# Seven of the eight feed-forward half-stages of a decoder layer as Strassen products

## The chip, the cores and the metric

The program runs on one core of one Trainium2 chip, in float32. Its engines are TensorE (PE in the rows; PEld is its weight load), VectorE (DVE), ScalarE (ACT), GpSimd (POOL) and SyncE (SP, which only issues loads and stores). The metric is the device time of one execution in microseconds, lower is better. The tolerance asks for nearly full float32 precision.

## The reference

One decoder layer for a prompt of 1024 tokens and 8 samples of 4 tokens, which share the weights: T = 1056 tokens in all, model width 1024, feed-forward width 4096. What is changed is the last line before the final norm:

```python
hp = hp + mixer_merge(att_o, ret_o, gr, ret_gn_g[l], ret_gn_b[l], w_out[l])
hp = hp + cross_attend(rms_norm(hp, g_xattn[l]), mk, mv, w_xq[l], w_xo[l])
hp = hp + sqrelu_mlp(rms_norm(hp, g_mlp[l]), w_up[l], w_down[l])

def sqrelu_mlp(xn, w_up, w_down):
    return jnp.square(jax.nn.relu(xn @ w_up)) @ w_down
```

The sample group goes through the same lines, and a final RMSNorm gives y.

## The kernel before

Activations lie transposed: 8 blocks of 128 features on the partitions, 1056 tokens along the free axis (`hT` is the residual). Every large product takes three matmuls in TensorE's float32r format: each operand is split in a high part (a rounding copy on ScalarE) and a low part (value minus high part, on VectorE), and hi·hi, lo·hi and hi·lo are summed in PSUM.

The weights come in *units* of 128 output features (1024 x 128, 512 KB, in two `raw` buffers loaded by SyncE). `split_hi` writes `whi` on ScalarE, `split_lo` writes `wlo` on VectorE, one unit ahead. A unit is three *chunks* of 352 tokens; `product` does a chunk as 8 k-blocks of three matmuls of 352 columns in one PSUM bank, in all 24 matmuls.

The feed-forward stage is four blocks of 1024 hidden features. Each has an up half-stage (8 units over `xhi`, `xlo`) and a down half-stage (8 units over `yhi`, `ylo`), so there are 8 half-stages of 576 matmuls. The operand of the up half-stage is the residual times the norm's gains; 1/rms of a token enters after the product, when VectorE makes `relu` from PSUM (L2417), and ScalarE squares it. The down half-stage adds PSUM into `hT` (L1903). GpSimd sums the squares for the norms (`squares`, L620 and L622); TensorE sums them over partitions (`norm_sum`), ScalarE takes the root, VectorE the reciprocal (`invert`).

Ahead of the feed-forward stage stand eight units of W_xo for the last chunk of tokens alone (`U_XB`, below *last-chunk units* 0 to 7): 24 matmuls each, after which VectorE adds to `hT` (L2392) and makes the low part of the next operand block (L1878).

There is no scheduler. Each engine works through a stream written out by hand, in order, and semaphore waits alone tie the streams together; an engine that waits holds up all that stands behind.

## Time and profile before

| | |
|---|---|
| three timed runs | 1514.53, 1516.85, 1517.3 us; median 1516.85 |
| profiled execution | span 1515.3 us |
| TensorE | busy 1491.6 us (98%), 9763 matmuls |
| VectorE | 657.5 us (43%) |
| ScalarE | 436.2 us (29%) |
| GpSimd | 251.8 us (17%) |
| feed-forward stage | from 763.7 us on |
| loads | 115.45 MB in all, about 46 GB/s in the feed-forward stage |

The span is first instruction to last of the one execution that was recorded. The records of TensorE overlap, since its matmuls are pipelined: the time that one costs is the distance between starts, not the length of its record. "L359" is line 359 of the kernel before.

### The profile page before, as it was taken

How to read it: one execution, taken by the hardware profiler on the slowest of the kernel's cores; microseconds unless marked ns; L12 is line 12 of the kernel's file. 1: busy time of each engine (PE TensorE's matmuls, PEld its weight loads, DVE VectorE, ACT ScalarE, POOL GpSimd, SP SyncE). 2: the span in 40 equal slices, each digit the busy share in tenths (PEclk: the TensorE clock that was granted, in tenths of full speed). 3: DMA queues.
4: the chain of work that ended last, by engine and by line, in shares of the span. 5: the costliest groups of instructions: out<-in, count | busy, mean ns of one | idle time of the engine just before them, and what ended most of it. 6: DMA issues, size and time to landing. Idle time of an engine off the chain costs nothing.

```text
span 1515.3 us, 24462 instructions
## 1 busy us (share of the span) xinstructions
PE 1491.6 (98%) x9763; PEld 1424.8 (94%) x9763; DVE 657.5 (43%) x1239; ACT 436.2 (29%) x833; POOL 251.8 (17%) x264
## 2 busy tenths in 40 slices
PE   7999999999999999999999999999999999999998
PEld 7999888888899988888999999999999999999998
DVE  5544876476654533442663322343223332233223
ACT  6422333244312322431443200332103320133112
POOL 1200111343465000235620000000000000000243
PEclk9999999999999999999999999999999999999999
DMA  7763111123322200366321111111111111111102
GB/s 221 213 194 95 42 30 29 56 60 100 102 58 79 67 24 25 123 212 200 120 64 47 42 56 42 42 42 56 42 43 55 42 43 55 42 43 47 50 28 115
DMA packets 153555, 115.45 MB, mean 76 GB/s; under 512 B 13680, under 2 KB 142896, under 8 KB 153200
## 3 DMA queue, kind: packets, MB, share of 16 engines
q1 hardware_dynamic: 142736, 79.11, 17.7%
q0 software_dynamic: 8544, 30.97, 6.0%
q10 hardware_dynamic: 2192, 4.20, 0.8%
q8 instruction: 59, 0.97, 0.3%
q14 instruction: 24, 0.20, 0.0%
HBM read 101.13 MB, written 14.16 MB: 76 GB/s over the span
## 4 chain that ended last, share of the span: by engine, by line
PE 92%; DVE 3%; issue 2%; POOL 1%; ACT 1%; DMA 1%; POOLq 0%; SPq 0%; ACTq 0%; DVEq 0%
PE ps L359 27%; PE ps L360 26%; PE ps L361 26%; PE ps L1258 4%; PE ps L1647 2%; PE ps L1665 2%; PE ps L1348 1%; PE ps L1374 1%; PE ps L1756 1%; DVE wlo L344 1%; PE ps L1769 0%; DVE state L2142 0%; POOL zb L695 0%; ACT whi L339 0%; DVE ylo L1878 0%
## 5 line engine op out<-in xcount | busy, mean ns | idle before, releaser
L359 PE MATMUL ps<-xhi,whi 128*128 128x352 f32 x1392 | 456.9, 328 | 8.0 <-DVE xlo L1936 3.5
L360 PE MATMUL ps<-xlo,whi 128*128 128x352 f32 x1392 | 448.0, 322 | 0.0
L361 PE MATMUL ps<-xhi,wlo 128*128 128x352 f32 x1392 | 448.0, 322 | 0.0
L359 PE MATMUL ps<-yhi,whi 128*128 128x352 f32 x1136 | 371.7, 327 | 0.6 <-DVE wlo L344 0.6
L361 PE MATMUL ps<-yhi,wlo 128*128 128x352 f32 x1136 | 364.4, 321 | 0.0
L360 PE MATMUL ps<-ylo,whi 128*128 128x352 f32 x1136 | 364.3, 321 | 0.0
L359 PEld LDWEIGHTS ps<-xhi,whi 128*128 128x128 f32 x1392 | 262.9, 189 | 17.1 <-issue 8.3
L360 PEld LDWEIGHTS ps<-xlo,whi 128*128 128x128 f32 x1392 | 262.9, 189 | 0.1
L361 PEld LDWEIGHTS ps<-xhi,wlo 128*128 128x128 f32 x1392 | 262.5, 189 | 0.0
L339 ACT ACTIVATE whi<-raw 128x1024 fp32r<-128x1024 f32 x130 | 137.2, 1055 | 370.6 <-PE ps L361 350.8
L359 PEld LDWEIGHTS ps<-yhi,whi 128*128 128x128 f32 x1136 | 213.1, 188 | 4.4 <-DVE wlo L344 2.1
L360 PEld LDWEIGHTS ps<-ylo,whi 128*128 128x128 f32 x1136 | 213.7, 188 | 1.5 <-issue 1.2
L361 PEld LDWEIGHTS ps<-yhi,wlo 128*128 128x128 f32 x1136 | 213.0, 188 | 0.0
L344 DVE TENSOR_TENSOR wlo<-raw,whi 128x1024 fp32r<-128x1024 f32 x130 | 166.9, 1284 | 70.9 <-ACT whi L339 70.9
L1903 DVE TENSOR_TENSOR hT<-ps,hT 128x352 f32 (+1 forms) x108 | 56.4, 523 | 253.9 <-PE ps L361 253.9
L2417 DVE SCALAR_TENSOR_TENSOR relu<-ps,rstd 128x352 f32<-128x352 f32 x96 | 50.3, 524 | 177.1 <-PE ps L361 175.8
L617 POOL TENSOR_TENSOR ss<-hT 128x528 f32<-128x528 f32 (+1 forms) x7 | 6.5, 946 | 654.4 <-DVE hT L1903 653.1
L1185 ACT ACTIVATE hsq<-relu 128x352 f32<-128x352 f32 x96 | 47.8, 498 | 229.9 <-DVE relu L2417 229.9
L620 POOL TENSOR_TENSOR sq<-hT 128x352 f32<-128x352 f32 (+1 forms) x51 | 65.2, 1279 | 97.4 <-issue 59.7
L622 POOL TENSOR_TENSOR ss<-ss,sq 128x352 f32<-128x352 f32 (+1 forms) x51 | 68.9, 1352 | 4.0
L2409 DVE TENSOR_TENSOR ylo<-hsq,yhi 128x352 f32 (+1 forms) x96 | 50.4, 525 | 31.8 <-ACT yhi L822 16.2
L822 ACT ACTIVATE yhi<-hsq 128x352 f32 (+1 forms) x96 | 47.8, 498 | 10.2 <-ACT hsq L1185 0.8
(274 smaller groups left out, 1311.1 us busy)
## 6 DMA issues: line engine op xcount, KB each, us to landing
raw<-in_w_up SPq DMA_DIRECT2D x32, 512.0 KB
raw<-in_w_down SPq DMA_DIRECT2D x32, 512.0 KB
raw<-in_w_xo SPq DMA_DIRECT2D x16, 512.0 KB
kx<-in_cache_mem_k POOLq DMA_DIRECT2D x16, 512.0 KB, 5.2
raw<-in_w_in SPq DMA_DIRECT2D x14, 512.0 KB
spill<-hT POOLq DMA_DIRECT2D x8, 528.0 KB, 6.9
xin<-in_x_prompt SPq DMA_DIRECT2D x8, 512.0 KB, 8.0
raw<-in_w_xk SPq DMA_DIRECT2D x8, 512.0 KB
```

Source lines behind the costliest of these rows:

```text
L339: act.activation(whi[:, q], raw_of(u, q), ACT.Copy).then_inc(s_whi, 1)
L344: dve.tensor_tensor(wlo[:, q], raw_of(u, q), whi[:, q].bitcast(F32), ALU.subtract).then_inc(s_wlo, 1)
L359: pe.matmul(out, whi[:, q, k, :], x1, start=k == 0, stop=False)
L360: pe.matmul(out, whi[:, q, k, :], x2, start=False, stop=False)
L361: mm = pe.matmul(out, wlo[:, q, k, :], x1, start=False, stop=k == KB - 1)
L620: st.did(pool.tensor_tensor(sq[:, 0:b - a], h, h, ALU.mult))
L622: last = pool.tensor_tensor(ss[:, a:b], ss[:, a:b], sq[:, 0:b - a], ALU.add)
L822: return act.activation(out, in_, ACT.Copy)
L1258: return pe.transpose(out, in_, ident[0:n, 0:n])
L1903: return dve.tensor_tensor(chunk(hT, u - m0, c), ps[:, (q + c) % 2, 0:CW], chunk(hT, u - m0, c), ALU.add)
L2409: dve.tensor_tensor(chunk(ylo, u - u0 + q, c), hsq[:, (q + c) % 2, :], chunk(yhi, u - u0 + q, c).bitcast(F32), ALU.subtract).then_inc(s_hl ...
L2417: dve.scalar_tensor_tensor(relu[:, (q + c) % 2, :], ps[:, gemm_bank(u + q, q, c), 0:CW], 0.0, rstd[:, c * CW:(c + 1) * CW], ALU.max, ALU.m ...
```

## The change

Seven half-stages (all but the last down half-stage) are computed as one level of Strassen's method in Winograd's form. With X the token operand and W the weights, both are cut in two along the contraction (512 features each); W is cut in two along the output features and X along the tokens (528 each). Seven products of half size replace eight:

- A *phase* is a half-stage: 7 products (`i` = 0 to 6) of 4 *jobs* each (`p`, 128 output features). A job is two PSUM banks of 264 tokens, 4 k-blocks, three matmuls: 24 matmuls of 264 columns. 28 jobs a phase, in the order of `JOBS`.
- Four of the token operands are sums. GpSimd makes them (`x_sum`, in two halves `g` of 1056 elements), each from the one before; ScalarE and VectorE split all seven (`operand_hi`, `operand_lo`), double-buffered in `tops`.
- Four weight operands are sums. They are made in place in the loaded piece (512 x 128, 256 KB) by a load issued by GpSimd that adds (`w_sum`), once the piece's split for the earlier product has been made. The chain of pieces is product 0, 2, 3, 6 and product 4, 5. Plain loads of 12 pieces a phase come from SyncE.
- `weight_hi` and `weight_lo` run three jobs ahead of TensorE (four slots).
- After a job VectorE adds the two banks to running sums (`job_evacuate`): none, one or two such steps a job. Job results of product 0 are copied by ScalarE; product 1 accumulates on top of product 0 in PSUM.
- In up phases ScalarE makes relu and square in place (`hidden`), 16 cells of 528 a phase. In down phases GpSimd adds the shared sums into `hT`, 12 adds of 528.
- The norm's 1/rms is now applied to the operand itself (`x_normed` on VectorE) before the products. Chunks 0 and 1 are normed inside the last-chunk units, chunk 2 after job 3.
- The last down half-stage stays as 8 units (`U_D`), with hidden values split by `last_hi` and `last_lo`.

Where VectorE stands at the end of the attention part: last-chunk units 0 and 1, before (`hT<-ps,hT` is a unit's evacuation, `wlo<-raw,whi` the weight split of the next unit).

```order
L344 TENSOR_TENSOR wlo<-raw,whi 128x1024
L2392 TENSOR_TENSOR hT<-ps,hT 128x352
L344 TENSOR_TENSOR wlo<-raw,whi 128x1024
L1878 SCALAR_TENSOR_TENSOR xlo<-hT,gains,xhi 128x1056
L2392 TENSOR_TENSOR hT<-ps,hT 128x352
L387 UNCONDITIONAL_BRANCH
L387 ISA
L344 TENSOR_TENSOR wlo<-raw,whi 128x1024
```

The same place now, to the evacuation of unit 5.

```order
L358 TENSOR_TENSOR wlo<-raw,whi 128x1024
L2737 TENSOR_TENSOR hT<-ps,hT 128x352
L358 TENSOR_TENSOR wlo<-raw,whi 128x1024
L2737 TENSOR_TENSOR hT<-ps,hT 128x352
L2166 RECIPROCAL rstd<-rstd 128x352 x2
L358 TENSOR_TENSOR wlo<-raw,whi 128x1024
L2737 TENSOR_TENSOR hT<-ps,hT 128x352
L2667 SCALAR_TENSOR_TENSOR xn<-hT,gains,rstd 128x704 x4
L358 TENSOR_TENSOR wlo<-raw,whi 128x1024
L2737 TENSOR_TENSOR hT<-ps,hT 128x352
L358 TENSOR_TENSOR wlo<-raw,whi 128x1024
L2737 TENSOR_TENSOR hT<-ps,hT 128x352
```

Two reciprocals now stand between the evacuation of unit 1 and the weight split for unit 3, and four norm steps of 704 elements between unit 2's evacuation and the split for unit 4.

GpSimd, before: from the last squares of the last-chunk units straight on to the squares of the last half-stage (`ss` is the sum of squares, `sq` the squares).

```order
L620 TENSOR_TENSOR sq<-hT 128x352
L622 TENSOR_TENSOR ss<-ss,sq 128x352
L617 TENSOR_TENSOR ss<-hT 128x528 x2
L620 TENSOR_TENSOR sq<-hT 128x528
L622 TENSOR_TENSOR ss<-ss,sq 128x528
```

GpSimd now, a stretch of a down phase: `wraw<-in_w_down` are the adding loads, `ch<-ch` operand sums, `hT<-hT,vsum` residual adds.

```order
L961 DMA wraw<-in_w_down 128x4x128 x3
L1000 TENSOR_TENSOR hT<-hT,vsum_124 128x528
L987 TENSOR_TENSOR ch<-ch 128x2x528
L961 DMA wraw<-in_w_down 128x4x128
L1000 TENSOR_TENSOR hT<-hT,vsum_125 128x528
L987 TENSOR_TENSOR ch<-ch 128x2x528
L961 DMA wraw<-in_w_down 128x4x128
L1000 TENSOR_TENSOR hT<-hT,vsum_126 128x528
L961 DMA wraw<-in_w_down 128x4x128
L1000 TENSOR_TENSOR hT<-hT,vsum_127 128x528
L1003 TENSOR_TENSOR hT<-hT,vsum_124 128x528
```

Where GpSimd had nothing to do, it now has loads, operand sums and residual adds in one stream; residual adds stand between the adding loads and the operand sums of product 5.

VectorE at the beginning of the last down half-stage, before: the last hidden rows (`relu`, `ylo`), then weight splits and evacuations by units.

```order
L2409 ISA
L2409 TENSOR_TENSOR ylo<-hsq,yhi 128x352
L387 REGISTER_ALU
L387 COMPARE_AND_BRANCH
L344 TENSOR_TENSOR wlo<-raw,whi 128x1024
L1903 TENSOR_TENSOR hT<-ps,hT 128x352 x3
L344 TENSOR_TENSOR wlo<-raw,whi 128x1024
L1903 TENSOR_TENSOR hT<-ps,hT 128x352 x3
```

The same place now: `ch<-ps,ch` are the evacuations of the last jobs, `yhi<-ch,xhi` low parts of hidden values, `wlo<-raw,whi` the weight split of the half-stage's first units.

```order
L2676 TENSOR_TENSOR wlo<-wraw,whi 128x512
L2729 TENSOR_TENSOR yhi<-ch,xhi 128x528
L2679 TENSOR_TENSOR ch<-ps,ch 128x528
L2729 TENSOR_TENSOR yhi<-ch,xhi 128x528 x2
L2679 TENSOR_TENSOR ch<-ps,ch 128x528
L2729 TENSOR_TENSOR yhi<-ch,xhi 128x528 x2
L358 TENSOR_TENSOR wlo<-raw,whi 128x1024
L2679 TENSOR_TENSOR ch<-ps,ch 128x528
L2729 TENSOR_TENSOR yhi<-ch,xhi 128x528 x2
L2679 TENSOR_TENSOR ch<-ps,ch 128x528
L2729 TENSOR_TENSOR yhi<-ch,xhi 128x528 x2
L358 TENSOR_TENSOR wlo<-raw,whi 128x1024
```

The first unit's weight split stands ahead of the evacuations of the last two jobs.

The core of the diff:

```diff
-U_MLP = U_XB + 8
-U_END = U_MLP + FC * 16
+U_D = U_XB + 8
...
+PHASES = 2 * FC - 1
+HT, QT = T // 2, T // 4
+KH = KB // 2
+JOBS = [(0, 0), (0, 1), (0, 2), (1, 0), (0, 3), (1, 1), (1, 2), (1, 3)] + [(i, p) for i in range(2, 7) for p in range(KH)]
+N_JOB = len(JOBS)
+N_ALL = PHASES * N_JOB
+PAIR_BANK = (2, 0, 6, 4)
 
 
...
+            def w_sum(ph, i, p):
+
+                j = {2: 0, 3: 2, 5: 4, 6: 3}[i]
+                pool.wait_ge(s_jlo, J_FROM + job_at(ph, j, p) + 1)
+                m, k = {2: (KH + p, 0), 3: (KH + p, 1), 5: (KH + p, 0), 6: (p, 1)}[i]
+                pool.dma_start(w_slot(i, p), w_from(ph, m, k), accum_op=ALU.add).then_inc(w_ready(ph, i, p)[0], 16)
...
+            def x_sum(ph, i, g):
+
+                up = ph % 2 == 0
+                b = xn if up else ch
...
+                    x, y, op = quarter(b, 1, 1, g), quarter(b, 0, 1, g), ALU.subtract
...
+                pool.tensor_tensor(operand(ph, i, g), x, y, op).then_inc(s_tadd, 1)
+
+            SUM_AT = {1: (2, 0), 2: (2, 1), 7: (3, 0), 8: (3, 1), 11: (4, 0), 12: (4, 1), 15: (5, 0), 16: (5, 1)}
+            for ph in range(PHASES):
+                for r in range(N_JOB):
+                    if r in SUM_AT:
+                        x_sum(ph, *SUM_AT[r])
+                    for i, r0 in ((2, 0), (3, 6), (6, 10), (5, 14)):
+                        if r0 <= r < r0 + KH:
+                            w_sum(ph, i, r - r0)
+                    if ph % 2 and 14 <= r < 18:
+                        p = r - 14
+                        pool.wait_ge(s_jev, evacuated(ph, 3, p))
+                        pool.tensor_tensor(hT[:, KH + p, 0:HT], hT[:, KH + p, 0:HT], vsum[p][:], ALU.add).then_inc(s_hadd, 1)
+                    if ph % 2 and 18 <= r < 22:
+                        p = r - 18
+                        pool.tensor_tensor(hT[:, KH + p, HT:T], hT[:, KH + p, HT:T], vsum[p][:], ALU.add).then_inc(s_hadd, 1)
...
+                        p = r - 22
+                        pool.wait_ge(s_jev, evacuated(ph, 5, p))
+                        pool.tensor_tensor(hT[:, p, HT:T], hT[:, p, HT:T], usum[:, p, :], ALU.subtract).then_inc(s_hadd, 1)
...
+            def operand_hi(ph, i, g):
+
+                n = 7 * ph + i
+                if n > 1:
+                    act.wait_ge(s_job, jobs_done(*divmod(n - 2, 7)))
...
+                copy(split_of(ph, i, 0)[:, 2 * g:2 * g + 2, :], operand(ph, i, g)).then_inc(s_thi, 1)
...
+            def weight_hi(j):
+
+                ph, r = divmod(j, N_JOB)
+                wait(act, s_job, j - 3)
+                act.wait_ge(*w_ready(ph, *JOBS[r]))
+                copy(w_split(whi, j), w_slot(*JOBS[r])).then_inc(s_jhi, 1)
...
+            for m in range(8):
+                if m < 7:
+                    split_hi(act, U_XB + m + 1, 1 - m % 2)
+                if m == 1:
+                    act.wait_ge(s_ev, chunks_before(U_XO))
+                    norm_root(0)
+                    norm_root(1)
+                if m in (4, 5):
+                    operand_hi(0, 0, m - 4)
...
+            for j in range(N_ALL + 1):
+                ph, r = divmod(j, N_JOB)
+                if j > 0:
+                    i, p = JOBS[(j - 1) % N_JOB]
+                    f = (j - 1) // N_JOB
+                    if i == 0:
+                        act.wait_ge(s_job, j)
+                        copy(two(usum[:, p, :]) if f % 2 else cell(ch, 0, 1, p), pair_out(p)).then_inc(s_uc, 1)
+                    if i == 1 and f % 2 == 0:
+                        act.wait_ge(s_job, j)
+                        hidden(f // 2, 1, p, pair_out(p), s_c11)
+                if split_at(j) is not None:
+                    operand_hi(*split_at(j))
+                if j == 3:
+                    norm_root(2)
+                if j + 3 < N_ALL:
+                    weight_hi(j + 3)
+                final = ph >= PHASES - 1 and (r > 24 or ph == PHASES)
+                if not final and j > 1:
...
+                if final:
+                    if r == 25:
+                        hidden_of(j - 2)
+                    p = r - 25 if ph < PHASES else 3
+                    last_hi(5, p)
+                    hidden_of(j - 1)
+                    last_hi(6, p)
+                    if r == 26:
+                        act.wait_ge(s_job, N_ALL - 2)
+                        split_hi(act, U_D, 0)
+            act.wait_ge(s_job, N_ALL)
...
-                    units(u0, 8, xhi, xlo, ready=lambda k: pe.wait_ge(s_lo, KB + 3 + k), before=lambda c: norm_sum(3) if c == 1 else None)
...
-                units(u0 + 8, 8 if f < FC - 1 else 6, yhi, ylo, before=lambda c: pe.wait_ge(s_hlo, 24 * f + 21 + c + 1))
...
+                if m == 1:
+                    norm_sum(3, range(2))
+
+            for j in range(N_ALL):
+                ph, r = divmod(j, N_JOB)
+                i, p = JOBS[r]
+                if j == 3:
+                    norm_sum(3, range(2, NCH))
+                if j == 4:
...
+                if i == 0 and ph > 0:
+                    pe.wait_ge(s_jev, evacuated(ph - 1, 6, p))
+                if i == 1:
+                    pe.wait_ge(s_uc, UC_FROM + KH * ph + p + 1)
+                if i == 2 and ph % 2 == 0:
+                    pe.wait_ge(s_c11, C11_FROM + KH * (ph // 2) + p + 1)
+                elif i > 1:
+                    pe.wait_ge(s_jev, evacuated(ph, i - 1, p))
+                pe.wait_ge(s_jlo, J_FROM + j + 1)
+                hi, lo = split_of(ph, i, 0), split_of(ph, i, 1)
+                for c in range(2):
+                    out = ps[:, PAIR_BANK[p] + c, 0:QT]
+                    for k in range(KH):
+                        if p == 0 and c == 0 and k % 2 == 0:
+                            pe.wait_ge(s_tlo, split_count(ph, i, k // 2))
+                        x1, x2 = hi[:, k, c * QT:(c + 1) * QT], lo[:, k, c * QT:(c + 1) * QT]
+                        pe.matmul(out, w_split(whi, j)[:, k, :], x1, start=k == 0 and i != 1, stop=False, skip_group_check=True)
+                        pe.matmul(out, w_split(whi, j)[:, k, :], x2, start=False, stop=False, skip_group_check=True)
+                        mm = pe.matmul(out, w_split(wlo, j)[:, k, :], x1, start=False, stop=k == KH - 1, skip_group_check=True)
+                mm.then_inc(s_job, 1)
...
+            pe.wait_ge(s_jev, evacuated(PHASES - 1, 6, 1))
+            units(U_D, 6, xhi, yhi, before=lambda c: pe.wait_ge(s_fhl, FHL_FROM + (KB if c == 0 else 2 * KB)))
...
+            def x_normed(k, a, b):
+                dve.scalar_tensor_tensor(xn[:, k, a:b], hT[:, k, a:b], gains[:, G_MLP, k:k + 1], rstd[:, a:b], ALU.mult, ALU.mult).then_inc(s_xn, 1)
...
+            def weight_lo(j):
+                dve.wait_ge(s_jhi, J_FROM + j + 1)
+                dve.tensor_tensor(w_split(wlo, j), w_slot(*JOBS[j % N_JOB]), w_split(whi, j).bitcast(F32), ALU.subtract).then_inc(s_jlo, 1)
+
+            def into(dst, x, y, op):
+                dve.tensor_tensor(dst, x, y, op).then_inc(s_jev, 1)
...
+                h11, h12, h21, h22 = (cell(hT, k, h, p) for k in range(2) for h in range(2))
+                u, v = two(usum[:, p, :]), two(vsum[p][:])
+                adds = HADD_FROM + 12 * (ph // 2)
+                if i == 1:
+                    into(h11, out, h11, ALU.add)
+                if i == 2:
+                    into(v, out, u, ALU.add)
+                if i == 3:
+                    into(v, out, v, ALU.subtract)
+                    into(u, out, u, ALU.subtract)
+                if i == 4:
+                    dve.wait_ge(s_hadd, adds + p + 1)
+                    into(h21, h21, out, ALU.subtract)
+                if i == 5:
+                    into(u, out, u, ALU.add)
+                    dve.wait_ge(s_hadd, adds + KH + p + 1)
+                    into(h22, out, h22, ALU.add)
+                if i == 6:
+                    dve.wait_ge(s_hadd, adds + 2 * KH + p + 1)
+                    into(h12, out, h12, ALU.add)
+
...
+            for m in range(8):
+                if m < 7:
+                    split_lo(dve, U_XB + m + 1, 1 - m % 2)
+                dve.wait_ge(s_mm, chunks_before(U_XB + m + 1))
+                dve.tensor_tensor(hT[:, m, 2 * CW:T], ps[:, m % 2, 0:CW], hT[:, m, 2 * CW:T], ALU.add).then_inc(s_ev, 3)
+                if m == 1:
+                    invert(3, 0)
+                    invert(3, 1)
+                if m == 2:
+                    for k in range(KH):
+                        x_normed(k, 0, 2 * CW)
+                if m in (4, 5):
+                    operand_lo(0, 0, m - 4)
+            weight_lo(0)
+            weight_lo(1)
+            for k in range(KH, KB):
+                x_normed(k, 0, 2 * CW)
+            weight_lo(2)
+            for j in range(N_ALL + 1):
+                ph, r = divmod(j, N_JOB)
+                if j > 0:
+                    job_evacuate(j - 1)
+                if split_at(j) is not None:
+                    operand_lo(*split_at(j))
+                if j == 3:
+                    invert(3, 2)
+                    for k in (0, 1, 4, 5, 2, 3, 6, 7):
+                        x_normed(k, 2 * CW, T)
+                if j + 3 < N_ALL:
+                    weight_lo(j + 3)
+                if ph == PHASES - 1 and 17 <= r < 21:
+                    last_lo(1, r - 17)
+                if ph == PHASES - 1 and 21 <= r < 25:
+                    last_lo(4, r - 21)
+                if ph == PHASES - 1 and r >= 25:
+                    last_lo(5, r - 25)
+                    last_lo(6, r - 25)
+                    if r == 26:
+                        split_lo(dve, U_D, 0)
+            last_lo(5, 3)
+            last_lo(6, 3)
+            run(U_D, 8, added(U_D), last=True)
```

## Rows read from the trace of the kernel before

**Rows 1.** The page: busy time of each engine; granted TensorE clock, 40 slices

```profile
PE 1491.6 (98%) x9763; PEld 1424.8 (94%) x9763; DVE 657.5 (43%) x1239; ACT 436.2 (29%) x833; POOL 251.8 (17%) x264
...
PEclk9999999999999999999999999999999999999999
```

**Rows 2.** The chain that ended last: start us, length us, engine, what

```profile
762.88 0.82 issue
767.76 1.77 PE ps L1246 x6
```

**Rows 3.** Sums over a stretch: us, busy us (count) by engine, clock

```profile
764.00:1476.00 712.00, 712.00 (x4475) 711.36 (x4473) 231.92 (x348) 167.36 (x264) 26.16 (x20) 1.00 0.16 46
```

**Rows 4.** TensorE in order of time: start us, length us, instruction

```profile
79.80 0.28 PE L359 MATMUL ps<-mnhi,whi 128*128 128x256 f32 x1
...
83.88 0.28 PE L360 MATMUL ps<-mnlo,whi 128*128 128x256 f32 x1
```

**Rows 5.** Groups of VectorE, 640 to 1476 us: busy us, mean ns, idle before

```profile
L344 DVE TENSOR_TENSOR wlo<-raw,whi 128x1024 fp32r<-128x1024 f32 x62 | 76.4, 1233 | 40.7 <-ACT whi L339 40.7
...
L1903 DVE TENSOR_TENSOR hT<-ps,hT 128x352 f32 x66 | 34.5, 523 | 172.6 <-PE ps L361 172.6
...
L1883 DVE RECIPROCAL rstd<-rstd 128x352 f32<-128x352 f32 x3 | 7.0, 2349 | 0.1
...
L2301 DVE TENSOR_TENSOR ylo<-ps,yhi 128x512 fp32r<-128x512 f32 x3 | 2.0, 689 | 5.8 <-ACT yhi L822 5.8
```

**Rows 6.** Timeline of VectorE around the last-chunk units

```profile
738.67 1.30 DVE L1878 SCALAR_TENSOR_TENSOR xlo<-hT,gains,xhi 128x1056 fp32r<-128x1056 f32 x1
740.10 0.53 DVE L2392 TENSOR_TENSOR hT<-ps,hT 128x352 f32<-128x352 f32 x1
...
753.86 1.68 DVE L1878 SCALAR_TENSOR_TENSOR xlo<-hT,gains,xhi  x1
...
763.09 0.51 DVE L2392 TENSOR_TENSOR hT<-ps,hT 128x352 f32 x1
```

**Rows 7.** Groups of ScalarE, 640 to 1476 us: busy us, mean ns, idle before

```profile
L339 ACT ACTIVATE whi<-raw 128x1024 fp32r<-128x1024 f32 x78 | 82.3, 1055 | 278.7 <-PE ps L361 263.1 <-issue 15.4
...
L822 ACT ACTIVATE kxT<-ps 128x512 f32<-128x512 f32 x16 | 9.6, 599 | 30.8 <-PE ps L1258 30.8
L826 ACT ACTIVATE xhi<-hT,gains x6 | 7.0, 1170 | 0.3 <-DVE hT L2392 0.3
...
L833 ACT ACTIVATE rstd<-ps,small 128x352 f32<-128x352 f32 x3 | 1.4, 552 | 0.0
L833 ACT ACT_TABLE_LOAD x1 | 1.3, 1283 | 3.6 <-PE ps L1246 3.6
```

**Rows 8.** Timeline of GpSimd: start us, length us

```profile
728.73 0.95 POOL L622 TENSOR_TENSOR ss<-ss,sq 128x352 f32<-128x352 f32 x1
733.01 0.77 POOL L620 TENSOR_TENSOR sq<-hT 128x352 f32<-128x352 f32 x1 [3.33 <-DVE hT L2349]
...
752.62 1.81 POOL L620 TENSOR_TENSOR sq<-hT 128x352 f32<-128x352 f32 x1
754.50 1.84 POOL L622 TENSOR_TENSOR ss<-ss,sq 128x352 f32<-128x352 f32 x1
...
1431.58 1.34 POOL L622 TENSOR_TENSOR ss<-ss,sq 128x528 f32<-128x528 f32 x1
```

**Rows 9.** GpSimd's issue of loads; then loads, KB, median us to landing

```profile
L730 POOL DMA_DIRECT2D sst<-in_state_ret x1 | 1.3, 1257 | 7.3 <-PE ps L1526 7.3
...
L708 POOL DMA_DIRECT2D kc<-in_cache_win_k x1 | 1.0, 953 | 1.4 <-PE ps L1258 1.4
...
sst<-in_state_ret POOLq DMA_DIRECT2D x1, 1024.0 KB, 6.9
...
kc<-in_cache_win_k POOLq DMA_DIRECT2D x1, 512.0 KB, 5.3
```

**Rows 10.** Timeline of TensorE's weight loads

```profile
80.05 0.19 PEld L359 LDWEIGHTS ps<-mnhi,whi 128*128 128x128 f32 x1
```

312 lines of the change are left out of this document (220 added, 92 removed).

## The prediction, made before the result was known

> **What bounds the kernel now.** I read the busy table and the clock row first, then the chain of waits, then sums by stage, then single instructions. The busy table has TensorE at 98% of a 1515.3 us span, and the granted clock stands at its upper level (2.4 GHz) in all 40 slices [rows 1]. The chain of waits has only small breaks near the feed-forward stage: 0.82 us where it begins and 1.77 us for six records of the norm's three column sums, 0.59 us each [rows 2]. From 764 to 1476 us TensorE is busy all 712 us with 4475 matmuls at clock 1.00 [rows 3]. So in this stage only TensorE time counts; what the other engines gain or lose is free until it makes TensorE wait.
>
> **What TensorE gets rid of.** I price a matmul by the distance between starts, since the records overlap. For 352 columns: 712 us less 1.8 us of norm sums, over the 4472 others, is 0.1588 us. For 256 columns, the starts 79.80 and 83.88 lie 34 matmuls apart: 0.1200 us [rows 4]. The slope is 0.0388/96 = 0.00040 us a column, so 264 columns cost 0.1232 us. It lies between two measured widths; the ends are 0.1200, as for 256, and 0.1238, in proportion from there.
> A half-stage before is 8 units x 3 chunks x 24 = 576 matmuls: 91.5 us. A Strassen phase is 28 jobs of 24 = 672 matmuls of 264 columns: 82.8 us, 2.96 us a job. The price falls by 8.7 us, not by an eighth (11.4), since the 0.017 us that a matmul costs above its columns' slope is now paid 672 times. Seven phases: -60.9 us. The ends of the pitch make it -76 and -58.
>
> **What the other engines must now do in 82.8 us.** Only totals and the tight links matter.
> VectorE: 28 weight low parts of 512 elements at 0.69, 14 operand low parts of 1056 at 1.30, and in a down phase 32 evacuations of 528 at about 0.71: 19.3 + 18.2 + 22.7 = 60 us (an up phase has 28 evacuations, 57 us). With its two-input work stretched as in the row at 753.86 (1.68 for 1.30) it is 70 us [rows 5, 6].
> ScalarE, up phase: 28 weight high parts at 0.60, 14 operand high parts at 1.17, four copies and 32 relu and square steps of 528 at 0.61 (599 ns for 512): 17 + 16 + 22 = 55 us [rows 7]. It loads no further activation table inside the phases.
> GpSimd has no row of its own for this: it was idle here. An add costs 1.34 us for 528 elements alone; 352 elements cost 0.77 alone, but 1.81 and 1.84 (product and add) when VectorE works at the same time [rows 8, 6]. From 0.95 for a 352-element add alone, 1056 is about 2.5 us. The issue of a weight-adding load lies near 0.8 us, below the 0.95 and 1.26 of the loads of 1024 and 2048 rows of 512 bytes [rows 9]. Up phase: 8 x 2.5 + 16 x 0.8 = 33 us. Down phase: 12 more adds of 528, 49 us. If every add met VectorE, times 1.84/0.95 = 1.94, the down phase takes 36 x 1.94 + 12.8 = 82.6 us: just the phase. This is the resource nearest to its limit.
> The Trainium skill (SBUF — State Buffer, "Who interferes with whom") says that a VectorE instruction with two SBUF inputs contends with a GpSimd instruction that reads SBUF, and one with at most one does not. The trace agrees: the row at 733.01, with VectorE idle, is short and those from 752 on, among two-input instructions, are long [rows 6, 8]. By that rule only 38 of VectorE's 60 us hurt, and the factor would be about 1.5, not 1.94.
> From the rows alone I take 1.7: when sums took 1.84 us, VectorE was busy about 3.4 of 3.8 us a unit (1.23 + 1.68 + 0.51), 0.9, and now it is busy 60 of 82.8, 0.72, so 1 + 0.94 x 0.72/0.9 = 1.75. In a down phase GpSimd then has, from about 43 us on, one load, a residual add, a sum, a load, an add and a sum in its queue before the fifth operand's second half: 2 x (0.8 + 2.3 + 4.2) = 14.6 us, so 57.8; ScalarE and VectorE add 1.17 + 1.30: 60.3 us. TensorE comes to the product at 20 x 2.96 = 59.2 and to its third k-block 0.7 later. About 0.4 us late, and VectorE waits behind GpSimd's residual adds next; with small hops I take 1 us a down phase, none in an up phase: **+3.0** (ends 0 and 24, see the rival).
>
> **The weight-adding loads.** Nothing in the trace adds while it loads. The nearest rows are plain loads from the same queue: 512 KB in 1024 rows of 512 bytes lands in 5.3 us, 1024 KB in 6.9 us [rows 9]. By their slope a plain 256 KB load lands in 4.5 us: the lower end. Three times that, if the source, the old value and the sum each cost what a row costs now, is 13.5 us: the upper end. I take 6, nearer to the row that is measured. The tight links are from product 2 to 3 and 4 to 5: the low part of a piece is made three jobs ahead of use and the next product of that piece is four jobs later, 20.7 us, of which the high and low part (1.3), the issue and GpSimd's lag (up to 5) come off. So 14 us of landing are hidden, and this term is 0 at both ends.
> The Trainium skill (DMA: Bandwidth & Descriptors, "Anatomy of one DMA") gives 2.0 us plus bytes at 436 GB/s, an estimate of 2.6 us for 256 KB. The measured 512 KB load took 5.3 where that gives 3.2, so short rows cost more here; this changes nothing in the sum.
>
> **The start.** The products need normed tokens, so the inversions of the norm, which before lay between matmuls of the first unit, now stand on VectorE inside the eight last-chunk units of W_xo, ahead of the next weight split. Unit 1 ends at 740.05, just before its evacuation [rows 6]. Two column sums 1.2 us, of which the root waits for the first, table load 1.28 and a root 0.5 [rows 2, 7] end at 742.6; then two reciprocals of 2.35 [rows 5] to 747.4, and the low part of unit 3's weights (1.23) to 748.7. TensorE finished unit 2 at 745.1: **3.6 us** idle. Next four norm steps of 704 elements (0.91 to 1.18 by rows at 738.67 and 753.86, so 4.2) after unit 2's evacuation end at 753.4, unit 4's weights at 754.6, TensorE was through at 752.6: **2.0 us**. Then VectorE has 2.5 us of work in 3.8 and catches up. At the end of the units the first job waits for the evacuation 0.5 and its low part 0.69 with hops, 1.5 against 0.8 before: **+0.7** [rows 2, 6]. The third reciprocal and eight norm steps (2.35 + 8 x 0.52 = 6.5 us) stand after job 3 and are hidden by three jobs of weights made ahead (8.9 us). Together **+6.3**; the ends are 0, if ScalarE is earlier than I think, and 9.
>
> **The end.** The last half-stage is an ordinary one and needs the hidden values' parts. On VectorE, the evacuations of the last two jobs stand behind the weight split of its first unit, which waits for ScalarE. ScalarE needs 3.7 us for step 25 (two pairs of relu and square, two copies) and 2.5 for step 26, then 1.06 for the weights; it ends 1.9 us after step 27 began, VectorE's split 1.3 later, 0.2 after TensorE's last job. Evacuation 0.7, relu, square, copy 1.85, low part 0.7, and once more for the last job: 6.9 us after that job. TensorE covers this with the unit's first chunk (24 x 0.159 = 3.8), begun 0.4 late: idle 0.4 + 2.7 = 3.1, **+3.2** (ends 0 and 7).
>
> **Sum.** 1515.3 - 60.9 + 3.0 + 6.3 + 3.2 = 1466.9 us of span. The three timed runs have their median 1.6 us above this span, so 1468.5; I say **1469**.
>
> **Rivals.**
> *All covers hold.* No term but the matmuls: 1515.3 - 60.9 + 1.6 = 1456. For it, VectorE and ScalarE have a quarter of each phase free; against it, the two reciprocals are a plain queue.
> *GpSimd becomes the bound in the down phases.* At factor 1.94 the queue above takes 16.4 us, and starts 4 us later since the six sums ahead are 0.6 longer each: the operand is there at 66 against 59.9, 6 us late, and VectorE's residual evacuations, which wait for GpSimd, cost 1 or 2 more: 8 us instead of 1 in three phases, +21: 1490. For it, rows from 752 on; against it, VectorE is 72% and not 90% busy.
> *The weight-adding loads land late: slower than before.* Each microsecond beyond 14 is paid at two links in seven phases, 14 us a microsecond. The gain of 48 us is gone at 14 + 48/14 = 17.4 us, 3.3 times the measured 512 KB load; at 20 us the time is 1469 + 84 = 1553. For it, no row shows such a load, and 16 a phase share the queue; against it, the plain rows.
> *The change doesn't deliver:* the 264-column matmul would be held by its weight load, 0.19 us in the records [rows 10]: 672 x 0.19 = 128 us a phase, +255 us. The 256-column matmuls with the same load follow each other at 0.120, so I give it 1%.
>
> **Chances and range.** The forecast (1460 to 1479) 0.60, all covers 0.09, GpSimd (1480 to 1506) 0.18, late loads 0.09, the weight load's 0.01, other 0.03. What a measurement of this kernel can tell from no change is 0.2%, 3 us: faster is the first three, 0.87; same 0.02; slower 0.11, the late loads, the weight load and a part of the rest. The range 1455 to 1498 leaves out the late loads and the tails.
>
> **What the new profile would show.** Right: matmuls of 264 columns 0.123 us apart, phases near 83 us (84 down), TensorE idle about 3.6 and 2 us before units 3 and 4 behind RECIPROCAL, and 3 us in the last half-stage behind the low part of hidden values. GpSimd's sums of 1056 near 4 us. Wrong: TensorE waiting in every phase for a weight's low part, with ScalarE's high part behind a weight-adding load (late loads); waits at the fifth product behind a GpSimd sum (GpSimd); a pitch off 0.123. A landing of over 14 us makes the forecast wrong whatever else holds.

## The result and the profile after

The changed kernel takes 1532.51 us (median of four runs, 1531.11 to 1533.08) against 1515.71 for the kernel before: a ratio of 1.0109, 95% interval 1.0094 to 1.0123. It is 1.1% slower, and the interval leaves out no change; 1469 was forecast. The profiled spans are 1531.1 and 1515.3 us, 15.8 us apart, and fall into four stretches (us):

| stretch of the profiled execution | before | after | difference | forecast |
|---|---|---|---|---|
| start to VectorE's last add ahead of the last-chunk units | 732.4 | 730.2 | -2.2 | 0 |
| from there to the first job | 31.3 | 39.4 | +8.1 | +6.3 |
| the seven changed half-stages, to the last matmul of the seventh | 643.0 | 647.4 | +4.4 | -57.9 |
| last half-stage and end | 108.6 | 114.1 | +5.5 | +3.2 |

The first stretch ends where VectorE's add starts, at 732.40 and 730.23; an expectation below calls this the addition of the first last-chunk unit, which comes 3.9 us later. The stretch holds nothing of the change; in the kernels below it ends anywhere from 730.0 to 732.8. So nearly the whole miss lies in the third row.

The busy table and clock row after the change, which answer to [rows 1], and the shares of the chain of waits, which answer to [rows 2]:

```profile
PE 1449.2 (95%) x10435; PEld 1375.1 (90%) x10435; DVE 1024.2 (67%) x1445; ACT 592.8 (39%) x1043; POOL 586.7 (38%) x468
...
PEclk9999999999999999999999999999999999999999
...
PE 71%; DVE 20%; issue 5%; ACT 2%; POOL 1%; DMA 1%; POOLq 0%; ACTq 0%; SPq 0%; DVEq 0%
```

VectorE went from 43 to 67% and now holds a fifth of the chain. The sums over the half-stages 0 to 3 and the last one, for [rows 3] (columns: stretch, its us, busy us and count of PE, PEld, DVE, ACT, POOL, granted clock, DMA share, GB/s):

```profile
769.60:860.90 91.30, 84.90 (x674) 83.89 (x675) 84.78 (x84) 50.04 (x75) 44.84 (x28) 0.98 0.56 96
860.90:959.10 98.20, 87.15 (x675) 86.09 (x674) 89.32 (x73) 35.77 (x50) 60.31 (x37) 0.95 0.47 76
959.10:1046.30 87.20, 83.81 (x674) 83.25 (x673) 73.71 (x72) 49.98 (x74) 38.79 (x24) 0.98 0.52 86
1046.30:1144.50 98.20, 87.40 (x674) 86.34 (x673) 89.07 (x73) 35.92 (x50) 60.91 (x37) 0.93 0.46 76
...
1417.00:1531.00 114.00, 104.71 (x669) 102.82 (x667) 32.36 (x51) 28.16 (x39) 40.31 (x34) 0.98 0.19 66
```

A down half-stage (the second and fourth row) takes 98.2 us where 83.8 was forecast. VectorE is busy 89 us of it; 60 were counted, 70 allowed. TensorE is busy only 87 us, and the granted clock is 0.95 and 0.93. What has grown on VectorE and GpSimd is in the groups from 769 to 1417 us (busy us, mean ns, idle before), which answer to [rows 5, 8, 9]:

```profile
L2676 DVE TENSOR_TENSOR wlo<-wraw,whi 128x512 fp32r<-128x512 f32 x196 | 261.9, 1340 | 19.0 <-ACT whi L1014 18.9
L2672 DVE TENSOR_TENSOR tops<-ch,tops 128x1056 fp32r<-128x1056 f32 x42 | 83.0, 1977 | 15.1 <-ACT tops L1014 14.7
L2672 DVE TENSOR_TENSOR tops<-tt,tops 128x1056 fp32r<-128x1056 f32 x32 | 73.0, 2282 | 11.2 <-ACT tops L1014 11.2
L2679 DVE TENSOR_TENSOR ch<-ps,ch 128x528 f32<-128x528 f32 x94 | 62.9, 696 | 14.6 <-PE ps L2106 14.1
...
L961 POOL DMA_DIRECT2D wraw<-in_w_up x64 | 85.3, 1373 | 91.9 <-DVE wlo L2676 91.6 <-issue 0.3
...
L961 POOL DMA_DIRECT2D wraw<-in_w_down x48 | 62.0, 1331 | 121.9 <-DVE wlo L2676 121.9
L987 POOL TENSOR_TENSOR tt<-tt,xn 128x1056 f32<-128x1056 f32 x16 | 47.8, 2986 | 0.0
```

A weight's low part (L2676) was priced at 0.69 us and has a mean of 1.34; an operand's low part (L2672) has 1.98 and 2.28 for 1.30. The evacuation L2679, one of whose inputs is in PSUM, stays at 0.70. Of all the evacuations from PSUM 15 overlap a sum or an add of GpSimd's, and none takes over 0.71. So only the subtractions with two SBUF inputs have grown, and the timelines show how. First VectorE, then GpSimd:

```profile
984.44 3.33 DVE L2676 TENSOR_TENSOR wlo<-wraw,whi 128x512 fp32r<-128x512 f32 x1 [0.69 <-ACT whi L1014]
987.69 0.69 DVE L2679 TENSOR_TENSOR ch<-ps,ch 128x528 f32<-128x528 f32 x1
...
1111.87 6.97 DVE L2676 TENSOR_TENSOR wlo<-wraw,whi 128x512 fp32r<-128x512 f32 x1
```

```profile
978.40 3.01 POOL L987 TENSOR_TENSOR tt<-tt,xn 128x1056 f32<-128x1056 f32 x1
983.44 1.29 POOL L961 DMA_DIRECT2D wraw<-in_w_up  x1 [2.03 <-DVE wlo L2676]
984.24 2.97 POOL L987 TENSOR_TENSOR tt<-tt,xn 128x1056 f32<-128x1056 f32 x1
...
1111.43 1.83 POOL L1000 TENSOR_TENSOR hT<-hT,vsum 128x528 f32<-128x528 f32 x1
1113.10 5.18 POOL L1003 TENSOR_TENSOR hT<-hT,vsum 128x528 f32<-128x528 f32 x4
```

GpSimd's sum ends at 984.24 + 2.97 = 987.21, VectorE's split at 987.77, 0.56 us later: it stood still for the sum and then did what was left of its 0.68. All 44 held splits end 0.55 to 0.56 us after the GpSimd instruction that they overlapped, all 22 held operand parts 1.12 to 1.13. The split at 1111.87 outlasted five adds, the last of which ends at 1118.28. Another 23 low parts overlap a GpSimd sum or add and keep their own time; 21 of them had begun before it, and then GpSimd's instruction is often the longer one: the add behind the operand part at 948.87 takes 2.28 us (at 949.03) for 1.34 alone. And TensorE, waiting (start, length, idle time and releaser), with sums for a stretch right behind the wait of 2.81 us:

```profile
746.43 0.43 PE L373 MATMUL ps<-yhi,whi 128*128 128x352 f32 x1 [3.60 <-DVE wlo L358]
...
1007.35 0.28 PE L2106 MATMUL ps<-tops,wlo 128*128 128x264 f32 x1
1010.45 0.47 PE L2104 MATMUL ps<-tops,whi 128*128 128x264 f32 x1 [2.81 <-DVE tops L2672]
1010.72 0.42 PE L2105 MATMUL ps<-tops,whi 128*128 128x264 f32 x1
...
1424.14 0.66 PE L373 MATMUL ps<-xhi,whi 128*128 128x352 f32 x1 [2.64 <-DVE yhi L2729]
```

```profile
1010.40:1014.00 3.60, 3.55 (x16) 3.55 (x17) 3.60 (x4) 0.04 (x1) 2.64 (x2) 0.53 0.14 17
```

After the idle 2.81 us the clock granted is 0.53, near the lower level, 1.2 GHz, and matmuls start 0.22 us apart instead of 0.12. In the seven half-stages the gaps between matmuls come to 57 us, and 191 matmuls go at this pace. Of the 57 us, 33 stand ahead of the third k-block of a product, where TensorE waits for the operand's second low part, and about 21 ahead of a job, where it waits for the weight's. The longest, 4.9 to 5.5 us, comes once in each down half-stage behind a split held by five adds; the one at 1111.87 ends at 1118.84, and TensorE starts at 1118.94.

### The profile page after: what moved, and what is told of

Same layout as the page of the kernel before. It is cut to its first block, busy times and chain, and to the rows that moved or that the text cites. A ratio compares the mean times of both kernels' runs of the same rounds, so it can differ in the third digit from the quotient of the medians.

```text
span 1531.1 us, 25442 instructions
## 1 busy us (share of the span) xinstructions
PE 1449.2 (95%) x10435; PEld 1375.1 (90%) x10435; DVE 1024.2 (67%) x1445; ACT 592.8 (39%) x1043; POOL 586.7 (38%) x468
## 3 DMA queue, kind: packets, MB, share of 16 engines
q8 instruction: 81, 1.33, 0.4%
## 4 chain that ended last, share of the span: by engine, by line
PE 71%; DVE 20%; issue 5%; ACT 2%; POOL 1%; DMA 1%; POOLq 0%; ACTq 0%; SPq 0%; DVEq 0%
PE ps L373 13%; PE ps L375 12%; PE ps L374 12%; PE ps L2104 7%; PE ps L2106 7%; PE ps L2105 7%; DVE wlo L2676 6%; DVE tops L2672 6%; PE ps L1518 4%; PE ps L1907 2%; PE ps L1925 2%; DVE ch L2679 1%; PE ps L1608 1%; PE ps L1634 1%; DVE vsum L2679 1%
## 5 line engine op out<-in xcount | busy, mean ns | idle before, releaser
L2104 PE MATMUL ps<-tops,whi 128*128 128x264 f32 x1568 | 457.9, 292 | 51.5 <-DVE tops L2672 30.1
L2106 PE MATMUL ps<-tops,wlo 128*128 128x264 f32 x1568 | 452.9, 289 | 0.0
L2105 PE MATMUL ps<-tops,whi 128*128 128x264 f32 x1568 | 452.6, 289 | 0.0
L2104 PEld LDWEIGHTS ps<-tops,whi 128*128 128x128 f32 x1568 | 303.1, 193 | 58.0 <-DVE tops L2672 34.0
L2105 PEld LDWEIGHTS ps<-tops,whi 128*128 128x128 f32 x1568 | 303.4, 194 | 0.1
L2106 PEld LDWEIGHTS ps<-tops,wlo 128*128 128x128 f32 x1568 | 303.4, 193 | 0.0
L373 PE MATMUL ps<-xhi,whi 128*128 128x352 f32 x816 | 271.2, 332 | 10.5 <-DVE xlo L2219 3.5
L2676 DVE TENSOR_TENSOR wlo<-wraw,whi 128x512 fp32r<-128x512 f32 x196 | 261.9, 1340 | 19.0 <-ACT whi L1014 18.9
L374 PE MATMUL ps<-xlo,whi 128*128 128x352 f32 x624 | 200.9, 322 | 0.0
L373 PE MATMUL ps<-yhi,whi 128*128 128x352 f32 x368 | 124.8, 339 | 4.1 <-DVE wlo L358 4.1
L961 POOL DMA_DIRECT2D wraw<-in_w_up x64 | 85.3, 1373 | 91.9 <-DVE wlo L2676 91.6
L375 PE MATMUL ps<-yhi,wlo 128*128 128x352 f32 x368 | 119.2, 324 | 0.0
L374 PE MATMUL ps<-ylo,whi 128*128 128x352 f32 x368 | 118.8, 323 | 0.0
```

What stands on the lines that cost most here:

```text
L373: pe.matmul(out, whi[:, q, k, :], x1, start=k == 0, stop=False)
L374: pe.matmul(out, whi[:, q, k, :], x2, start=False, stop=False)
L375: mm = pe.matmul(out, wlo[:, q, k, :], x1, start=False, stop=k == KB - 1)
L961: pool.dma_start(w_slot(i, p), w_from(ph, m, k), accum_op=ALU.add).then_inc(w_ready(ph, i, p)[0], 16)
L2104: pe.matmul(out, w_split(whi, j)[:, k, :], x1, start=k == 0 and i != 1, stop=False, skip_group_check=True)
L2105: pe.matmul(out, w_split(whi, j)[:, k, :], x2, start=False, stop=False, skip_group_check=True)
```

## What the experiments showed

The experiments are one run each, but for e9_start_again with four. Half-stages are in us from first job to first job (half-stage 6 to its last matmul); the kernel before has 93.5 for half-stage 0, with the norm's column sums, and 91.6 for each other.

| kernel | time | half-stage 0 | 1, 3, 5 (down) | 2, 4, 6 (up) |
|---|---|---|---|---|
| changed | 1532.5 | 91.3 | 98.2, 98.2, 98.3 | 87.2, 86.0, 88.3 |
| e1_short_sums | 1485.4 | 91.3 | 88.3, 87.2, 88.1 | 81.6, 81.6, 81.5 |
| e2_plain_loads | 1509.8 | 89.2 | 94.4, 94.8, 94.5 | 83.2, 83.2, 83.0 |
| e3_pieces | 1506.9 | 89.9 | 93.2, 92.5, 92.4 | 82.2, 82.2, 84.1 |
| e3b_pieces_nogap | 1509.5 | 88.7 | 97.1, 95.7, 94.3 | 81.6, 81.6, 81.5 |
| e4_vector_sums | 1477.8 | 82.3 | 88.2, 88.7, 88.9 | 81.6, 81.6, 81.5 |
| e5_all_vector | 1458.9 | 82.3 | 81.6, 81.6, 81.6 | 81.6, 81.6, 81.5 |
| e6_taking_turns | 1460.3 | 82.3 | 83.2, 83.4, 83.4 | 81.6, 81.6, 81.5 |
| e7_start | 1453.9 | 82.4 | 81.6, 81.6, 81.6 | 81.6, 81.6, 81.5 |
| e8_copies | 1493.0 | 91.9 | 90.4, 90.1, 89.6 | 81.6, 81.6, 81.5 |
| e9_start_again | 1454.6 | 82.4 | 81.6, 81.6, 81.6 | 81.6, 81.6, 81.5 |
| e10_memsets | 1484.5 | 91.9 | 87.9, 88.6, 87.3 | 81.6, 81.6, 81.5 |
| e11_vector_plain | 1456.5 | 82.4 | 81.6, 81.6, 81.6 | 81.6, 81.6, 81.5 |

**e1: take the sums away.**

```diff
-                pool.tensor_tensor(operand(ph, i, g), x, y, op).then_inc(s_tadd, 1)
+                w = HT if ph == 0 else 8
+                pool.tensor_tensor(operand(ph, i, g)[:, :, 0:w], x[:, :, 0:w], y[:, :, 0:w], op).then_inc(s_tadd, 1)
```

> Left out: in half-stages 1 to 6 GpSimd's sums of operands write 8 of each block's 528 tokens (half-stage 0 keeps them whole), so that this part of the operands isn't computed; all else runs as in the changed kernel. Theory A (VectorE's subtractions that read two SBUF operands stand still while one of GpSimd's sums runs, and TensorE waits for them): with sums of a few hundredths of a microsecond the up half-stages 2, 4 and 6 come down from 86 to 88 us to 82 to 84, the down half-stages 1, 3 and 5, which keep the adds to the running sum, from 98 to 88 to 92; the low halves of the weight pairs in half-stages 2, 4 and 6 all take 0.67 to 0.72 us; the whole comes to 1480 to 1500 us. Theory B (the adding loads and their issue on GpSimd hold things up): nothing changes but GpSimd's load, 1525 to 1533 us.

Measured 1485.4 us, as theory A says. The half-stages that lost their long sums fall by 4 to 11 us, the up ones slightly below A's 82 to 84; half-stage 0, which kept them, stays at 91.3.

**e2: plain loads in place of adding ones.**

```diff
-                pool.dma_start(w_slot(i, p), w_from(ph, m, k), accum_op=ALU.add).then_inc(w_ready(ph, i, p)[0], 16)
+                pool.dma_start(w_slot(i, p), w_from(ph, m, k)).then_inc(w_ready(ph, i, p)[0], 16)
```

> Left out: the second block of each weight pair replaces the first in place of being added to it (a plain load from the same queue), so that the weight sums aren't computed. Theory B (adding loads take longer to issue and to land, and the weight split waits for them): 1490 to 1515 us, and the down half-stages lose more than 3 us each. Theory A (VectorE stands still behind GpSimd's sums): 1527 to 1533 us, half-stages within 1.5 us of the changed kernel's.

Measured 1509.8 us: theory A, as stated, fails by 17 us and B holds. GpSimd's rows say why both have a part:

```profile
973.09 0.75 POOL L961 DMA_DIRECT2D wraw<-in_w_up  x1 [9.95 <-DVE wlo L2676]
973.86 2.48 POOL L987 TENSOR_TENSOR tt<-tt,xn 128x1056 f32<-128x1056 f32 x1
978.36 0.76 POOL L961 DMA_DIRECT2D wraw<-in_w_up  x1 [2.02 <-DVE wlo L2676]
979.13 2.49 POOL L987 TENSOR_TENSOR tt<-tt,xn 128x1056 f32<-128x1056 f32 x1
```

A plain issue takes 0.75 us, an adding one 1.29, the last 0.49 of it inside the record of the sum behind it. Issue, sum and a wait of 2.0 us for VectorE's split follow each other in a ring: the sum holds the split, the split releases the next issue, and behind that is the next sum. One turn is 5.27 us here (979.13 - 973.86) and was 5.84 (984.24 - 978.40), against 2.91 us for one of TensorE's jobs. So I amended A: the adding load costs only by way of GpSimd's sums. e11 tests this. What e2 doesn't separate is the shorter issue from the earlier landing: a plain load of the same queue lands in 3.2 us, an adding one in 4.7. In the changed kernel ScalarE's high parts wait 43 us in all for landings (19 waits, up to 4.1 us; waits in all, times, longest):

```profile
ACT whi L1014 <- DMA wraw<-in_w_down: 22.3, 10, 3.9
ACT whi L1014 <- DMA wraw<-in_w_up: 20.9, 9, 4.1
```

In e2 it is about 2 us, and none in e4 and e5, which have the adding loads without GpSimd's operand sums.

**e3 and e3b: the sums in four pieces, with and without a wait between them.**

```diff
+                o = operand(ph, i, g)
+                for n in range(4):
+                    c = slice(n % 2 * QT, (n % 2 + 1) * QT)
+                    piece = pool.tensor_tensor(o[:, n // 2, c], x[:, n // 2, c], y[:, n // 2, c], op)
+                    if n < 3:
+                        st.did(piece)
+                        st.settle()
+                piece.then_inc(s_tadd, 1)
```

(e3b settles once, ahead of the last line.)

> Each of GpSimd's operand sums (1056 elements a partition) is issued as four of 264, each after the end of the one before; nothing is left out. Theory A (a VectorE instruction with two SBUF operands waits for the one GpSimd instruction that is running, and runs when it ends): a wait of up to 3.0 us becomes one of up to 0.8 us, so half-stages lose 2 to 6 us each and the whole comes to 1500 to 1518 us. Rival C (the two engines share a fixed bandwidth, so that the sum of the two amounts of work counts, in whatever pieces): no change, 1528 to 1536 us, and a weight split beside a sum still takes up to 3.9 us.

> Each operand sum as four of 264 elements, as in e3_pieces, with no wait between the four; nothing is left out. Theory A with starving (no turn for VectorE between GpSimd instructions that follow each other at once): splits beside a sum wait for all four and take up to 4 us, half-stages as in the changed kernel within 4 us, the whole 1520 to 1540 us. Rival (VectorE gets its turn at the end of each GpSimd instruction): splits wait for one piece, and the whole is 1495 to 1512 us, as with the waits between (1506.85).

e3 took 1506.9 us, in A's range; shared bandwidth would have changed nothing. e3b took 1509.5, in the range of its rival, but its rows show both. VectorE, then GpSimd:

```profile
976.70 3.88 DVE L2679 TENSOR_TENSOR tops<-tt,tops 128x1056 fp32r<-128x1056 f32 x1 [1.74 <-ACT tops L1021]
...
983.77 1.87 DVE L2679 TENSOR_TENSOR tops<-tt,tops 128x1056 fp32r<-128x1056 f32 x1
985.56 1.24 DVE L2683 TENSOR_TENSOR wlo<-wraw,whi 128x512 fp32r<-128x512 f32 x1
```

```profile
976.03 3.42 POOL L990 TENSOR_TENSOR tt<-tt,xn 128x264 f32<-128x264 f32 x4
...
982.53 4.88 POOL L990 TENSOR_TENSOR tt<-tt,xn 128x264 f32<-128x264 f32 x4
```

At 976.70 VectorE's instruction stands still for all four pieces (976.03 + 3.42 + 1.13 = 980.58, its end). At 983.77 the engines take turns, and the four pieces need 4.88 us in place of 3.42. What decides which of the two happens stays open.

**e4 and e5: the sums, then the adds too, on VectorE.** e4 moves x_sum to VectorE (pool becomes dve in it) with SUM_AT = {3: (2, 0), 4: (2, 1), 7: (3, 0), ...} and calls it behind weight_lo in VectorE's loop; e5 adds there:

```diff
+                if ph < PHASES and ph % 2 and 14 <= r < 26:
+                    p = (r - 14) % KH
+                    m, h, of = ((KH + p, 0, vsum[p][:]), (KH + p, 1, vsum[p][:]), (p, 1, usum[:, p, :]))[(r - 14) // KH]
+                    dve.wait_ge(s_jev, evacuated(ph, 3 if r < 22 else 5, p))
+                    x = slice(h * HT, (h + 1) * HT)
+                    dve.tensor_tensor(hT[:, m, x], hT[:, m, x], of, ALU.add if r < 22 else ALU.subtract).then_inc(s_hadd, 1)
```

> The operand sums move from GpSimd to VectorE, eight instructions of 1056 elements a half-stage, each in the row where its operand's split is or two rows before; GpSimd keeps the adding loads and the adds to the running sum. Nothing is left out. Theory A (VectorE loses time by standing still beside GpSimd, not by its own work): VectorE has 8 x 1.24 = 9.9 us more of its own work per half-stage and no stalls in the up half-stages, which come to 83 to 85 us; the down ones, with the adds to the running sum still on GpSimd, to 86 to 92; the whole to 1470 to 1495 us. Rival D (VectorE is simply full: 89 of 98 us busy in the down half-stages): 1530 to 1550 us.

> As with the operand sums on VectorE (1477.8 us; down half-stages 88.2 to 88.9), and the twelve adds to the running sum of each down half-stage on VectorE as well, in the rows where GpSimd had them; GpSimd keeps the adding loads alone. Nothing is left out. Theory A (what is left in the down half-stages is VectorE standing still behind GpSimd's adds: one split of 7.58 us beside five adds in a row): the down half-stages come to 81.5 to 83.5 us, as the up ones (81.5), and the whole to 1458 to 1466 us. Rival D (VectorE is full there, and 12 x 0.69 us more of its own work makes it later): down half-stages of 88 us and more, 1475 to 1490 us.

Both as theory A says: 1477.8 and 1458.9 us; e4's up half-stages even lie 1.4 us below A's range. What was left in e4's down half-stages is mainly one place, here on VectorE and on GpSimd:

```profile
1076.97 7.58 DVE L2643 TENSOR_TENSOR tops<-ch,tops 128x1056 fp32r<-128x1056 f32 x1
```

```profile
1076.54 1.85 POOL L971 TENSOR_TENSOR hT<-hT,vsum 128x528 f32<-128x528 f32 x1
1077.83 5.59 POOL L974 TENSOR_TENSOR hT<-hT,vsum 128x528 f32<-128x528 f32 x4
```

In e5 it is gone. Its half-stages 1 and 2, with the columns of the sums above:

```profile
854.20:935.80 81.60, 81.60 (x674) 81.60 (x673) 71.04 (x94) 35.72 (x50) 20.42 (x17) 1.00 0.54 88
935.80:1017.40 81.60, 81.60 (x675) 81.60 (x674) 62.03 (x78) 49.66 (x74) 20.92 (x17) 1.00 0.58 94
```

TensorE has no gap, the clock is 1.00, and VectorE, with all of GpSimd's sums and adds put on top of its own, is busy 71 us of a down half-stage where it was busy 89.

**e6: GpSimd's adds one at a time.** As e4, and before each of eight adds:

```diff
+                        pool.wait_ge(s_jlo, J_FROM + ph * N_JOB + r + 3)
```

> As with the operand sums on VectorE, with the adds to the running sum on GpSimd, of which eight now each wait until the low half of the next weight pair is through on VectorE; nothing is left out. Theory A with starving (VectorE's instruction doesn't get its turn between two GpSimd instructions that follow each other at once): with a VectorE instruction let through between any two, no split takes over 3.2 us (7.58 before), the down half-stages come from 88.6 to 83 to 86 us and the whole to 1460 to 1472 us. Rival (VectorE loses the sum of GpSimd's times, in whatever order): the same 88 us and 1474 to 1481.

Measured 1460.3 us, down half-stages 83.2 to 83.4: the adds stay on GpSimd, and of their price of about 7 us a down half-stage all but 1.8 goes. The longest low part takes no longer 7.58 but 3.24 us. So here the cost was that VectorE got no turn between adds that follow each other at once.

**e8 and e10: what in a GpSimd instruction holds VectorE.** For half-stages 1 to 6 (in e10 with the second line):

```diff
+                    pool.tensor_copy(operand(ph, i, g), x).then_inc(s_tadd, 1)
...
+                    pool.memset(operand(ph, i, g), 0.0).then_inc(s_tadd, 1)
```

> Left out: in half-stages 1 to 6 GpSimd copies the first operand of each sum in place of adding the second, so that these operands aren't the sums; the changed kernel otherwise. Theory G (only a GpSimd instruction that reads two operands holds VectorE's two-operand instructions): weight splits beside the copies take 0.67 to 0.72 us and the whole comes to 1483 to 1492 us, as with the sums cut short (1485.4). Theory H (any GpSimd instruction that reads and writes these many elements holds them): splits beside a copy end 0.5 to 0.6 us behind its end, as beside a sum, and the whole lies between 1495 and 1530 us, by the length of the copy.

> Left out: in half-stages 1 to 6 GpSimd writes zeros in place of each operand sum, reading nothing; the changed kernel otherwise. Theory J (GpSimd's writing alone holds VectorE's two-operand instructions): a split beside a memset ends 0.5 to 0.6 us behind it, as beside a copy or a sum, and its time goes with the memset's length; the whole 1485 to 1495 us. Theory K (only what GpSimd reads holds them): splits beside a memset take 0.67 to 0.72 us, the up half-stages 81.5, the whole 1483 to 1489 us. The splits' rows decide, the whole hardly can.

Copies (e8: VectorE, then GpSimd):

```profile
953.07 2.67 DVE L2679 TENSOR_TENSOR wlo<-wraw,whi 128x512 fp32r<-128x512 f32 x1
```

```profile
953.59 1.60 POOL L990 COPY tt<-xn 128x1056 f32<-128x1056 f32 x1
```

Memsets (e10: VectorE, then GpSimd):

```profile
979.51 1.25 DVE L2675 TENSOR_TENSOR tops<-tt,tops 128x1056 fp32r<-128x1056 f32 x1
980.68 0.68 DVE L2679 TENSOR_TENSOR wlo<-wraw,whi 128x512 fp32r<-128x512 f32 x1
```

```profile
979.59 1.52 POOL L990 MEMSET tt<- 128x1056 f32 x1
```

Beside a copy the split ends at 955.74, 0.55 us after it (955.19): theory H by the rows, while the whole, 1493.0, lies between the two ranges. Beside memsets all 51 low parts that overlap no add take their own time within 2%: theory K. So GpSimd's reading of SBUF holds VectorE's two-input instruction, and one read operand is enough. The Trainium skill (SBUF — State Buffer, "Who interferes with whom") says this, that a GpSimd instruction which only writes does not contend, and that the shared ports are an exclusive lock; the rows agree. The prediction used the first of these, who contends, and not the lock.

**e11: plain loads where GpSimd makes no sums.** The edits of e5 and e2 together.

> Left out: the weight sums, as in e2_plain_loads (plain loads from the same queue); operand sums and adds to the running sum on VectorE, as in e5_all_vector. Plain loads gave 22 us where GpSimd also made the sums. Theory A2 (they gave it by way of GpSimd's and VectorE's turns: the issue of an adding load, 0.53 us longer, lies in each turn): where GpSimd makes no sums they give nothing, half-stages 81.4 to 82.4 us, the whole 1455 to 1461. Rival B (adding loads hold the weight splits up by themselves): a gain of 5 us or more here too, 1454 us or less with half-stages under 81.

Measured 1456.5 us with half-stages as in e5 to 0.1 us. The amended theory holds: where GpSimd makes no sums, an adding load costs nothing. That it is the issue which lengthens the turn stays argued. e5 took 2.4 us more, and its first job came 2.5 us later (771.9 and 769.4), ahead of which the two don't differ.

**e7 and e9: the start.** As e5, with VectorE's block for the last-chunk units rearranged; e9 moves ScalarE's roots and first high halves behind the weight copies in the same way (m == 2, and m in (5, 6)).

```diff
-                if m == 1:
-                    invert(3, 0)
-                    invert(3, 1)
-                if m == 2:
-                    for k in range(KH):
-                        x_normed(k, 0, 2 * CW)
...
+                if m in (2, 3):
+                    invert(3, m - 2)
+                if m in (4, 5):
+                    for k in (2 * m - 8, 2 * m - 7):
+                        x_normed(k, 0, 2 * CW)
```

> As with operand sums and adds to the running sum on VectorE, and in the last-chunk units VectorE's two reciprocals and four steps of the norm are spread over four units, each behind its unit's weight split, in place of two blocks of 4.7 us. Nothing is left out. Theory E (the 5.9 us by which the first job starts later than before come from weight splits queued behind those blocks on VectorE): the two gaps of TensorE there (3.9 and 0.9 us) go, the first job starts at 764 to 766.5 us in place of 769.9, and the whole is 3 to 6 us less than without the spreading. Rival F (the start hangs on the chain norm, operand, split, first job, whatever stands between): the first job starts at 768.5 to 771 us and the whole changes by less than 1.5 us.

> As e7_start, and on ScalarE the square roots and the two high halves of the first operand come behind the weight copy of their unit in place of ahead of it; nothing is left out. From VectorE's addition of the first last-chunk unit to the first job it took 31.3 us before, 39.4 in the changed kernel and 38.1 in e7_start. Theory E2 (what is left of the late start is weight copies queued on ScalarE behind a wait for VectorE's norm): no gap of TensorE over 1 us in the last-chunk units ahead of the last one, the stretch 33.5 to 36.5 us, the whole 1448 to 1455 us. Rival F (the stretch hangs on the norm's own chain): 37.5 to 39 us again, the whole 1452 to 1459.

e7 took 1453.9 us, 5.0 less than e5. But the stretch in question shrank only from 39.4 to 38.1; of the rest 2.3 us lie ahead of it and 1.4 behind the half-stages, where the two don't differ. Neither theory names this: TensorE's idle 3.60 us went, and 2.23 us came some units later. e9's stretch is 37.4: outside E2's range, and 0.1 below F's. VectorE's rows in e9 show why the order matters little:

```profile
743.44 2.35 DVE L2126 RECIPROCAL rstd<-rstd 128x352 f32<-128x352 f32 x1 [0.43 <-ACT rstd L1315]
...
752.33 3.02 DVE L2627 SCALAR_TENSOR_TENSOR xn<-hT,gains,rstd 128x704 f32<-128x704 f32 x2
755.28 0.51 DVE L2730 TENSOR_TENSOR hT<-ps,hT 128x352 f32<-128x352 f32 x1
755.71 1.21 DVE L358 TENSOR_TENSOR wlo<-raw,whi 128x1024 fp32r<-128x1024 f32 x1
756.85 3.02 DVE L2627 SCALAR_TENSOR_TENSOR xn<-hT,gains,rstd 128x704 f32<-128x704 f32 x2
```

From 743.44 to 765.1 VectorE waits for another engine for 0.17 us in all: its own queue is the bound. The norm steps themselves take 1.5 us each beside GpSimd's squares, where a block of four in e5 took 4.7. Timed, e9 takes 1454.58 us (four runs, 1453.01 to 1458.05), a ratio to before of 0.9586, 95% interval 0.9570 to 0.9602: faster than both kernels. That it beats e5 or e7 isn't shown, since its own four runs lie 5.0 us apart.

## Why the prediction was wrong

**The matmuls: right, and better by 10 us.** 17 distances from 1005.28 to 1007.35 give 0.1218 us, the 4475 at full pace 0.1214; 0.1232 was forecast from [rows 4]. The weight load (0.193 us in the records, 0.19 in [rows 10]) doesn't set the pace. Left alone, as in e5, the seven half-stages take 571.7 us, so the term is -71.3 and not -60.9; about 1 us of that is two column sums of the norm, which now stand ahead of the first job.

**GpSimd and VectorE: the step that failed.** It is the term "+3.0 (ends 0 and 24, see the rival)", which measured 647.4 - 571.7 = +75.7: 54.6 of it for the operand sums (e4) and 21.1 for the adds (e5). The span missed its forecast by 64.2 us: 72.7 from this term, 1.8 and 2.3 from the start and the end, less 10.4 at the matmuls and 2.2 ahead of the change. The bound of 24 was wrong as well, since three readings under it were:

- *Who pays.* I stretched GpSimd's sums by 1.7 and gave VectorE 70 us of an allowed 83. GpSimd's own work came out about as priced alone: a sum takes 2.48 us in e2, and its records 2.8 to 3.0 in the changed kernel, where near 4 was forecast. VectorE paid: its 28 + 14 low parts took about 193 us more in the seven half-stages than at 0.68 and 1.25 each.
- *How much.* I weighed the ratio with VectorE's busy share, as if the two shared something. The rows of before already showed turns: the product at 752.62 ends at 754.43, and VectorE's step at 753.86 ends 1.11 us later; GpSimd's sum at 754.50 ends 0.80 after that step [rows 6, 8]. So 1.68 isn't 1.30 stretched, but a wait for a short GpSimd instruction. The wait has the length of the other's instruction, and I had just priced that at 2.5 us, twice a VectorE instruction.
- *What is chained to it.* I checked one chain, GpSimd's queue up to the fifth operand. The ring of issue, sum and split goes at 5.8 us a turn against jobs of 2.9 and uses up the lead of three jobs: in half-stage 1 a weight's low part is ready 3.8 to 7.2 us before its job in e5, and 0.1 us before jobs 14, 19 and 20 in the changed kernel. Plain loads (e2) took 25 of the 75.7 us off, by a shorter issue, an earlier landing or both.

Idle time then often costs twice: of the 75.7 us about 57 are gaps, and the other 18 or so are matmuls near 1.2 GHz behind them. Not every gap has them: behind the idle 2.81 us ahead of 1010.45 the clock is 0.53, behind 2.80 us ahead of 1195.85 it is 1.00 (to 1199.5). No term had that; the clock had been at its upper level throughout [rows 1, 3].

**The adding loads: right in landing time, and hidden only without GpSimd's sums.** They land in 4.7 and 4.6 us; 6 was taken [rows 9]. In e5 nothing waits for them. In the changed kernel ScalarE does, 43 us in all: the cover of 14 us allowed 5 for GpSimd's lag, and the held splits delayed the issues. The rows of the issues (KB each, median us to landing):

```profile
wraw<-in_w_up POOLq DMA_DIRECT2D x64, 256.0 KB, 4.7
wraw<-in_w_up SPq DMA_DIRECT2D x48, 256.0 KB, 3.6
wraw<-in_w_down POOLq DMA_DIRECT2D x48, 256.0 KB, 4.6
```

The issue was taken at 0.8, which holds for a plain load alone (0.75); an adding one is 1.33 to 1.37.

**The start: right in kind, +8.1 for +6.3.** The two idle times are where they were put, 3.60 and 0.55 us for 3.6 and 2.0; what is added is the lower clock behind the first (0.70 from 746.4 to 752.0) and the two column sums, 0.9 us. **The end: +5.5 for +3.2.** The wait is 2.64 us behind the hidden values' low part, 2.7 forecast; again the clock behind it (0.75 from 1424 to 1430) was not in the sum.

**The rivals.** The 0.11 for slower stood on late loads, with landings over 14 us; they took 4.7. The sign given for it, ScalarE's high part behind an adding load, is in the trace all the same, with another cause. The rival with GpSimd had the right pair of engines, but priced the down half-stages alone, at +21, and on the wrong engine; against e5 the four others lost 4 to 9 us each as well. It belonged at the head of the slower side. Its sign was to be "waits at the fifth product behind a GpSimd sum". TensorE does wait there in each down half-stage, 4.9 to 5.5 us, but for a weight split held by adds, and 0.1 us for the operand. For most of TensorE's waits the trace names VectorE, and for these three nothing; only the ends of VectorE's rows, set beside GpSimd's, show what VectorE waited for.

## What to carry to other kernels

Before work is put on an idle GpSimd, list VectorE's instructions with two SBUF inputs beside it: each can lose the whole length of a GpSimd instruction that reads SBUF. Give GpSimd short instructions with a wait between, or do the work on VectorE: there the same sums cost half as long and held nobody. And where TensorE is the bound, price idle time with what the clock may take behind it.

## What the runs showed of the hardware

- Beside five GpSimd adds in a row one VectorE split took 6.97 us (alone 0.68); with a wait between the adds (e6) no split took over 2.41 us, and no operand part over 3.24 (alone 1.25).
- In 24 of the 66 held rows VectorE's instruction had begun 0.53 to 0.64 us before the sum's record and was held all the same (990.70 and 991.32). Each such sum stands right behind the issue of a load, which had begun before VectorE's instruction; plain loads (e2) show the same. What GpSimd does in that overlap wasn't tried.
- An adding load of 256 KB costs GpSimd 0.53 us more to issue than a plain one (1.29 and 0.76), and lands in 4.7 us against 3.2.
